# First up matrix on loan, an earlier addition in the odd layer, and last down matrices in row chunks

## The chip, the cores and the metric

One core of one Trainium2 chip runs the whole program. The metric is the device time of one execution in microseconds (us), given as the median over several runs. TensorE (PE) does the matrix products, VectorE (DVE) and ScalarE (ACT) the elementwise work, and SyncE (SP) issues nearly all loads from HBM, in the order in which they are written in its program: a load that waits holds back every load behind it.

## What is computed

Two residual layers over 256 tokens of 1024 features in float32, with a final norm. The even layer (layer 0) mixes by gated and windowed attention, the odd one (layer 1) by dilated attention and one output projection. Each layer then adds a cross-attention and a mixture of 16 experts. Cut to what matters here:

```python
for layer in range(DEPTH):                      # DEPTH = 2
    n = rms_norm(h, ln_mix[layer])
    mix = even_mixer(...) if layer % 2 == 0 else odd_mixer(...)
    h = h + mix
    h = h + cross_attention(rms_norm(h, ln_cross[layer]), rms_norm(mem, ln_mem[layer]), ...)
    h = h + hier_moe(rms_norm(h, ln_ffn[layer]), ...)
return rms_norm(h, ln_final)

# hier_moe: top-1 group of 4, top-2 experts of 4 in it
hid = silu(t @ w_gate) * (t @ w_up)             # each expert: 1024 x 512, twice
y = y + (hid * gate) @ w_down                   # and 512 x 1024
```

All 48 expert matrices of a layer, 2 MB each, are read in each layer, since some token may choose any of them.

## The kernel before

**Experts.** The 16 experts of a layer are worked off in 8 duos (0 to 7, so the eighth duo is duo 7), each with up to 64 token slots for either of its two experts. A duo has three products, called here by the code's names: ("gate", q), ("up", q) and ("down", q). Each reads two matrices of 2 MB. The order of the products is PRODUCTS (L412): gate 0, up 0, gate 1, down 0, up 1, gate 2, down 1, up 2, and so on to gate 7, up 7, down 6, down 7. PE runs them one behind the other; the two experts of a duo share the array, each on 64 of its columns.

**Weights.** Matrices arrive in `ring`, six slots of 2 MB, in the order of the products. Five of a layer's 48 have a place of their own (HELD, L422), which other tiles lend: four for the middle duos, and `early_slot`, the scratch that later holds the rows, hidden activations and selectors of the experts. EARLY names the matrix that lies there; it is loaded in two halves (`borrowed`, L662).

**When a slot is loaded again.** SP loads a matrix into a slot when PE has read what was in it (`ring_used`). For the first loads behind the first products of a layer it is finer: `load_expert` (L636) cuts a matrix into four quarters of 512 KB and issues each when PE has passed the same quarter of the product that read the slot (`quarter_used`). Of the matrices so loaded there are five, m = 7 to 11: the second of down 0, both of up 1, both of gate 2. The loads of up 7, down 6 and down 7 come in two halves each, with a semaphore for either half. For down 7 the half is one of columns (`by_half`, L691): the left 512 output features, then the right.

**The last product.** `last_down_products` (L1779) makes the left half of the output for all four row chunks of the matrices (c), counts `y_half`, waits for the right columns and makes the right half. ACT and DVE copy each half to `ysb`, and four products (`scat`) scatter the rows to the tokens; DVE adds them to `h`.

**The odd layer's output projection** is done by seven block products, called "11", "s3", "12", "s2", "s1", "s4" and "22". DVE's norm "5" (L2174) adds them to `h`: `add_left_and_first` adds all but the last, `add_out("22", ...)` adds "22" to the left columns of the second tile of 128 tokens. PE turns `h` for the next projection tile by tile (`norm`, L1337) and takes the second tile when that addition is done.

Of the kernel before, what the change touches and what calls it, by code (L numbers as in the profile page):

```python
# [19 lines left out]
ALU = mybir.AluOpType  # L20
# [3 lines left out]
P = 128  # L24
# [20 lines left out]
GROUPS = 4  # L45
# [9 lines left out]
RING = 6  # L55
# [55 lines left out]
def encoder(nc, x, mem, norm_gains, ln_final, rel_table, even_w_in, even_w_out,  # L111
# [3 lines left out]
    with ExitStack() as ctx:  # L115
# [130 lines left out]
        hidr, silur = (xg[:, FC * n:FC * (n + 1), 2, :] for n in range(2))  # L246
        kcur = a.take(TILES)
# [39 lines left out]
        unread = passing(P)  # L287
# [23 lines left out]
        down_half = sem("left_columns_of_last_down_matrices_landed")  # L311
# [109 lines left out]
        EARLY = PLACE["gate", 0]  # L421
# [169 lines left out]
        def _(sp):  # L591
# [36 lines left out]
            def experts(l):  # L628
# [7 lines left out]
                def load_expert(l, m, behind):  # L636
                    if behind in (0, 1, 3):
                        turn = (behind + 1) // 2
                        for n in range(QUARTERS):
                            if n < QUARTERS - 1:  # L640
                                sp.wait_ge(quarter_used, (QUARTERS - 1) * (3 * l + turn) + n + 1)
                            else:
                                sp.wait_ge((gate_ps, up_ps, gate_ps)[turn], l * DUOS + (1, 1, 2)[turn])
                            cols = slice(n * SLOT // QUARTERS, (n + 1) * SLOT // QUARTERS)
                            for i in (m, m + 1)[:1 if behind == 0 else 2]:
                                k = ring_index(l, i)
                                sp.dma_start(matrix(l, i)[:, cols], rows_of(i)[:, cols]).then_inc(landed[k % RING], 16)
                    elif behind not in (2, 4):
                        load(ring_index(l, m), matrix(l, m), rows_of(m))
# [41 lines left out]
                def by_half(m, n):  # L691
                    w = rows_of(m)
                    if m < MATRICES - 2:
                        cut = slice(n * SLOT // 2, (n + 1) * SLOT // 2)
                        return matrix(l, m)[:, cut], w[:, cut]
# [3 lines left out]
                for pair, first in ((MATRICES - 6, up_half), (MATRICES - 4, next_half), (MATRICES - 2, down_half)):  # L699
                    if pair == MATRICES - 2:  # L700
                        second_pass(l)
                    for n in range(2):
                        for m in (pair, pair + 1):
                            k = ring_index(l, m)
                            if n == 0:
                                sp.wait_ge(ring_used, k - RING + 1)
                            dst, src = by_half(m, n)
                            sp.dma_start(dst, src).then_inc(landed[k % RING] if n else first, 16)
# [295 lines left out]
        def _(act):  # L1004
# [95 lines left out]
            def experts(l):  # L1100
# [17 lines left out]
                def silu_of(q):  # L1118
                    x = l * DUOS + q
                    act.wait_ge(gate_ps, x + 1)  # L1120
                    if x:
                        act.wait_ge(hT_ps, x)
                    nc.scalar.activation(silu.rearrange("p c f -> p f c"), bank[0].rearrange("p (f c) -> p f c", c=FC),  # L1123
                                         ACT.Silu).then_inc(silu_sb, 1)
# [166 lines left out]
        def _(pe):  # L1291
# [341 lines left out]
            def experts(l, name):  # L1633
# [145 lines left out]
                def last_down_products():  # L1779
                    q = DUOS - 1  # L1780
                    m = PLACE["down", q]
                    pe.wait_ge(down_half, 32 * (l + 1))
                    pe.wait_ge(hT_sb, l * DUOS + q + 1)
                    pe.wait_ge(fourth_read, (GROUPS - 1) * (l + 1))
                    for f in range(2):
                        if f:
                            last.then_inc(y_half, 1)
                            matrix_in(pe, l, m)
                            matrix_in(pe, l, m + 1)
                        for c in range(FC):  # L1790
                            last = down_part(q, f, c, LAST_DOWN, last_hidT)
                    last.then_inc(y_ps, 1)
# [272 lines left out]
        def _(dve):  # L2065
# [108 lines left out]
            def norm(name, middle=lambda: None):  # L2174
# [90 lines left out]
                else:  # L2265
                    if name == "5":
                        add_left_and_first()
                    else:
                        add(at, 0)
                        add(at, 1)  # L2270
                    dve.wait_ge(ssq_act, i + 1)
                    variance(0)
                    step(rsqrt(rst, [0]))
                    for n in range(2):
                        f = 1 - n if name == "5" else n
                        if name != "5":
                            add(at, 2 + f)
                            dve.wait_ge(resid, at + 3 + f)
                        elif n:
                            add_out("22", 1, f, 2)  # L2280
                            dve.wait_ge(resid, at + 4)
                        squares(f)
                    evacuate_norm(dve, False, name)
                    step(v.tensor_tensor(sums[:, 1:2], sums[:, 1:2], sums[:, 2:3], ALU.add))
                    variance(1)
                    rsqrt(rst, [1]).then_inc(rstd_set, 1)
                    dve.wait_ge(rstd_set, i + 1)
# [252 lines left out]
            def experts(l):  # L2540
# [9 lines left out]
                def hidden(q):  # L2550
# [3 lines left out]
                    if x:  # L2554
                        dve.wait_ge(hT_ps, x)
                    v.tensor_tensor(hid.rearrange("p c f -> p f c"), bank[1].rearrange("p (f c) -> p f c", c=FC),  # L2556
                                    silu.rearrange("p c f -> p f c"), ALU.mult).then_inc(hid_sb, 1)
# [242 lines left out]
```

## Time and profile before

| what | us |
|---|---|
| median of 3 runs | 986.41 |
| the three runs | 986.41, 991.2, 986.0 |
| the profiled execution's own time | 992.08 |
| its span, first to last instruction | 990.2 |
| PE busy in the span | 951.9 |
| DVE busy | 395.9 |
| ACT busy | 196.6 |

The span is 1.9 us shorter than the execution's time. PE is busy for 96% of the span, so the time is PE's work and the 38 us in which it has none. The order of stages along the span is: layer 0's mixer and cross-attention (to 203 us), its experts (to 425), the odd layer's mixer (to 713) and cross-attention (to 757), its experts (to 981), the final norm.

### The profile page before, as it was taken

How to read it: one execution, taken by the hardware profiler on the slowest of the kernel's cores; microseconds unless marked ns; L12 is line 12 of the kernel's file. 1: busy time of each engine (PE TensorE's matmuls, PEld its weight loads, DVE VectorE, ACT ScalarE, POOL GpSimd, SP SyncE). 2: the span in 40 equal slices, each digit the busy share in tenths (PEclk: the TensorE clock that was granted, in tenths of full speed). 3: DMA queues.
4: the chain of work that ended last, by engine and by line, in shares of the span. 5: the costliest groups of instructions: out<-in, count | busy, mean ns of one | idle time of the engine just before them, and what ended most of it. 6: DMA issues, size and time to landing. Idle time of an engine off the chain costs nothing. (4 is left out here: it accounts for less than half of the span.)

```text
span 990.2 us, 12419 instructions
## 1 busy us (share of the span) xinstructions
PE 951.9 (96%) x4968; PEld 590.6 (60%) x4968; DVE 395.9 (40%) x861; ACT 196.6 (20%) x392; POOL 11.1 (1%) x21
## 2 busy tenths in 40 slices
PE   8999999999989999999999999999999998999986
PEld 5568558563333333388999999998475433333322
DVE  3325423332121212167766666656644312121205
ACT  3005403022212221111011110110122221212102
POOL 1020000000000000000000000000000000000000
PEclk8999999989999999999999999999999999999988
DMA  9794294449999999999766656753693599999992
GB/s 339 281 353 143 85 376 176 153 156 356 416 430 427 428 424 417 378 274 246 199 178 156 162 150 151 213 194 137 274 424 121 204 395 431 427 429 426 418 376 92
DMA packets 118199, 282.55 MB, mean 285 GB/s; under 512 B 4598, under 2 KB 82758, under 8 KB 106120
## 3 DMA queue, kind: packets, MB, share of 16 engines
q1 hardware_dynamic: 116704, 278.18, 76.5%
q0 software_dynamic: 1168, 3.40, 1.0%
q8 instruction: 34, 0.56, 0.2%
q10 hardware_dynamic: 280, 0.31, 0.1%
q14 instruction: 13, 0.11, 0.0%
HBM read 280.76 MB, written 1.11 MB: 285 GB/s over the span
## 5 line engine op out<-in xcount | busy, mean ns | idle before, releaser
L1306 PE MATMUL banks<-ring,scratch 128*64 128x512 f32 (+2 forms) x1696 | 427.6, 573 | 16.2 <-DMA ring<-expert_w_up_in 8.0
L1306 PEld LDWEIGHTS banks<-ring,scratch 128*64 128x64 f32 (+1 forms) x1696 | 162.0, 148 | 225.5 <-issue 224.2
L1306 PE MATMUL banks<-late,ring 128*128 128x256 f32 (+1 forms) x704 | 119.6, 330 | 0.8 <-ACT late L851 0.7
L1006 ACT ACTIVATE scratch<-banks 128x512 f32<-128x512 f32 (+4 forms) x84 | 58.0, 702 | 282.9 <-PE banks L1309 194.0
L1306 PEld LDWEIGHTS banks<-late,ring 128*128 128x128 f32 x704 | 107.4, 191 | 11.0 <-issue 1.6
L2580 DVE TENSOR_SCALAR scratch<-banks 32x1024 f32<-32x1024 f32 x28 | 34.2, 1223 | 191.7 <-PE banks L1306 191.5
L1306 PE MATMUL banks<-scratch 128*128 128x128 f32 (+5 forms) x492 | 110.6, 391 | 0.0
L1306 PEld LDWEIGHTS banks<-scratch 128*128 128x128 f32 (+2 forms) x492 | 60.7, 173 | 42.2 <-issue 38.0
L1306 PE MATMUL banks<-ring,late 128*128 128x512 f32 (+3 forms) x288 | 82.8, 442 | 1.0 <-DVE late L2337 1.0
L1306 PE MATMUL banks<-scratch,ring 128*128 128x128 f32 (+1 forms) x464 | 71.0, 311 | 0.9 <-DMA ring<-xkv_w_in 0.9
L1306 PEld LDWEIGHTS banks<-scratch,ring 128*128 128x128 f32 x464 | 64.7, 196 | 6.4 <-DMA ring<-xkv_w_in 2.0
L1306 PEld LDWEIGHTS banks<-ring,late 128*128 128x128 f32 x288 | 49.2, 190 | 30.8 <-issue 24.9
L2556 DVE TENSOR_TENSOR scratch<-banks,scratch 128x512 f32<-128x512 f32 x16 | 16.9, 1055 | 111.3 <-PE banks L1306 111.3
L1306 PE MATMUL banks<-late,scratch 128*128 128x128 f32 (+2 forms) x384 | 58.2, 306 | 0.0
L1306 PEld LDWEIGHTS banks<-late,scratch 128*128 128x128 f32 (+1 forms) x384 | 45.8, 187 | 0.4
L1006 ACT ACTIVATE late<-banks 128x384 f32<-128x384 f32 (+2 forms) x15 | 6.4, 424 | 144.7 <-PE banks L1306 144.7
L2703 DVE TENSOR_TENSOR late<-banks,late 128x384 f32<-128x384 f32 (+1 forms) x42 | 19.1, 454 | 33.2 <-PE banks L1306 33.2
L1306 PE MATMUL banks<-scratch,late 128*128 128x192 f32 (+2 forms) x144 | 31.7, 362 | 0.0
L2681 DVE TENSOR_TENSOR scratch<-ring,scratch 128x1536 f32<-128x1536 f32 (+1 forms) x21 | 31.1, 1482 | 0.1
L2104 DVE TENSOR_TENSOR h<-banks,h 128x512 f32<-128x512 f32 x20 | 13.6, 690 | 34.7 <-PE banks L1306 34.4
L1123 ACT ACTIVATE scratch<-banks 128x512 f32<-128x512 f32 x16 | 17.1, 1071 | 52.0 <-PE banks L1306 52.0
L1306 PEld LDWEIGHTS banks<-scratch,late 128*128 128x128 f32 x144 | 24.3, 190 | 4.3 <-issue 3.6
(213 smaller groups left out, 679.8 us busy)
## 6 DMA issues: line engine op xcount, KB each, us to landing
ring<-expert_w_up_in SPq DMA_DIRECT2D x22, 2048.0 KB, 16.5
ring<-expert_w_down_in SPq DMA_DIRECT2D x22, 2048.0 KB, 13.8
ring<-expert_w_gate_in SPq DMA_DIRECT2D x20, 2048.0 KB, 15.2
ring<-odd_w_in_in SPq DMA_DIRECT2D x72, 512.0 KB, 6.5
ring<-expert_w_down_in SPq DMA_DIRECT2D x16, 1024.0 KB, 13.4
ring<-xkv_w_in SPq DMA_DIRECT2D x4, 2048.0 KB, 11.7
scratch<-expert_w_gate_in SPq DMA_DIRECT2D x4, 2048.0 KB, 10.7
ring<-expert_w_up_in SPq DMA_DIRECT2D x16, 512.0 KB, 8.1
```

What stands on the lines that cost most here:

```text
L1006: return nc.scalar.activation(dst, src, ACT.Copy)
L1123: nc.scalar.activation(silu.rearrange("p c f -> p f c"), bank[0].rearrange("p (f c) -> p f c", c=FC), ACT.Silu).then_inc(silu_sb, 1)
L1306: return giving_back(nc.tensor.matmul(dst, lhsT, rhs, start=start, stop=stop))
L2104: v.tensor_tensor(r, b[:, :], r, ALU.add).then_inc(resid, 1)
L2556: v.tensor_tensor(hid.rearrange("p c f -> p f c"), bank[1].rearrange("p (f c) -> p f c", c=FC), silu.rearrange("p c f -> p f c"), ALU.mult ...
L2580: last = v.tensor_scalar(dst, src, 1.0, None, ALU.mult)
L2681: v.tensor_tensor(out, plus, minus, ALU.subtract).then_inc(w_sums, 1)
L2703: last = v.tensor_tensor(to[:, 0:cols], b, plus, ALU.add)
```

## The change

- EARLY is the first up matrix (m = 2) in place of the first gate matrix (m = 0). Both gate 0 matrices then lie in the ring, and of up 0 only the second. So the quarters of gate 0 free two slots and those of up 0 one: SP loads m = 7 and 8 behind gate 0, and m = 9 behind up 0. ScalarE writes silu of duo 0 to a place of its own (`silur`), since up 0 still reads `early_slot`.
- Norm "5" on DVE takes the sum of squares of the right columns and the addition of "22" ahead of the inverse roots, which are made for both tiles at once, behind the scaling of the norm's chunks.
- The two matrices of down 7 arrive in four chunks of rows each (512 KB, 4 KB a partition), with a semaphore for each of the first three. PE makes both column halves of a chunk before the next chunk, and counts `y_half` just ahead of the last two products.

```diff
-        EARLY = PLACE["gate", 0]
+        EARLY = PLACE["up", 0]
...
-                    if behind in (0, 1, 3):
+                    if behind in (0, 2, 3):
                         turn = (behind + 1) // 2
...
-                            for i in (m, m + 1)[:1 if behind == 0 else 2]:
+                            for i in (m, m + 1)[:1 if behind == 2 else 2]:
...
-                    elif behind not in (2, 4):
+                    elif behind not in (1, 4):
...
-                    cut = slice(n * 512, (n + 1) * 512)
-                    return (v.rearrange("p (c n) -> p c n", c=FC)[:, :, cut] for v in (matrix(l, m), w))
+                def by_part(m, n, parts):
+                    rows = slice(n * SLOT // parts, (n + 1) * SLOT // parts)
+                    return matrix(l, m)[:, rows], rows_of(m)[:, rows]
...
-                    for n in range(2):
+                    parts = len(first) + 1
+                    for n in range(parts):
                         for m in (pair, pair + 1):
...
-                    pe.wait_ge(down_half, 32 * (l + 1))
                     pe.wait_ge(hT_sb, l * DUOS + q + 1)
-                    pe.wait_ge(fourth_read, (GROUPS - 1) * (l + 1))
-                    for f in range(2):
-                        if f:
-                            last.then_inc(y_half, 1)
+                    for c in range(FC):
+                        if c < FC - 1:
+                            pe.wait_ge(down_chunk[c], 32 * (l + 1))
+                        else:
                             matrix_in(pe, l, m)
                             matrix_in(pe, l, m + 1)
-                        for c in range(FC):
+                        for f in range(2):
                             last = down_part(q, f, c, LAST_DOWN, last_hidT)
+                            if c == FC - 1 and f == 0:
+                                last.then_inc(y_half, 1)
...
                     if name == "5":
                         add_left_and_first()
+                        squares(1)
+                        add_out("22", 1, 0, 2)
+                        dve.wait_ge(resid, at + 4)
+                        squares(0)
+                        evacuate_norm(dve, False, name)
+                        both_roots()
```

SP's queue at the start of layer 0's experts, first as it was: the quarters of the second down 0 matrix, then those of both up 1 matrices.

```order
L647 DMA ring<-expert_w_down_in 128x1024 [waits quarters_of_first_duo_used] x3
L647 DMA ring<-expert_w_down_in 128x1024 [waits gate_products_in_psum]
L647 DMA ring<-expert_w_up_in 128x1024 [waits quarters_of_first_duo_used]
L647 DMA ring<-expert_w_up_in 128x1024
...
L647 DMA ring<-expert_w_up_in 128x1024 [waits up_products_in_psum]
L647 DMA ring<-expert_w_up_in 128x1024
L647 DMA ring<-expert_w_gate_in 128x1024 [waits quarters_of_first_duo_used]
```

And as it is now (helper lines moved from L647 to L651).

```order
L651 DMA ring<-expert_w_down_in 128x1024 [waits quarters_of_first_duo_used]
L651 DMA ring<-expert_w_up_in 128x1024
...
L651 DMA ring<-expert_w_down_in 128x1024 [waits gate_products_in_psum]
L651 DMA ring<-expert_w_up_in 128x1024
L651 DMA ring<-expert_w_up_in 128x1024 [waits quarters_of_first_duo_used] x3
L651 DMA ring<-expert_w_up_in 128x1024 [waits up_products_in_psum]
L651 DMA ring<-expert_w_gate_in 128x1024 [waits quarters_of_first_duo_used]
```

The quarters of the first up 1 matrix moved from behind up 0 to behind gate 0, one product earlier; the loads from gate 2 on stand where they stood.

PE at the end of layer 0's experts, before: down 7 (eight products for each column half) and the scatter products. The names in brackets are semaphores; weights_landed0 and 5 tell of the right columns.

```order
L1306 MATMUL banks<-ring,scratch 64x512 [waits fourth_scatter_added,hidden_transposed_in_sbuf,left_columns_of_last_down_matrices_landed]
L1306 MATMUL banks<-ring,scratch 64x512 x7
L1306 MATMUL banks<-ring,scratch 64x512 [waits weights_landed0,weights_landed5]
L1306 MATMUL banks<-ring,scratch 64x512 x7
L1306 MATMUL banks<-scratch 128x256 [waits second_tile_of_output_in_sbuf,first_tile_of_output_in_sbuf]
```

And now.

```order
L1307 MATMUL banks<-ring,scratch 64x512 [waits chunk0_of_last_down_matrices_landed,hidden_transposed_in_sbuf]
L1307 MATMUL banks<-ring,scratch 64x512 x3
L1307 MATMUL banks<-ring,scratch 64x512 [waits chunk1_of_last_down_matrices_landed]
L1307 MATMUL banks<-ring,scratch 64x512 x3
L1307 MATMUL banks<-ring,scratch 64x512 [waits chunk2_of_last_down_matrices_landed]
L1307 MATMUL banks<-ring,scratch 64x512 x3
L1307 MATMUL banks<-ring,scratch 64x512 [waits weights_landed0,weights_landed5]
L1307 MATMUL banks<-ring,scratch 64x512 x3
L1307 MATMUL banks<-scratch 128x256 [waits second_tile_of_output_in_sbuf,first_tile_of_output_in_sbuf]
```

Four products instead of eight stand behind the last wait for a load, and two instead of eight between the end of the left half and the first scatter product.

DVE in norm "5", before: the addition of "s4", the roots of the first tile (one of the three equal turns is shown), the squares of the right columns, the addition of "22".

```order
L2143 TENSOR_TENSOR h<-banks,h 128x512 [waits block_product_in_psum,vector_step_done]
L2194 TENSOR_SCALAR var<-ssq 128x1 [waits tile0_squares_summed]
L2085 TENSOR_SCALAR seed<-var 128x1 [waits vector_step_done]
L2090 SCALAR_TENSOR_TENSOR tmp<-seed,var 128x1 [waits vector_step_done]
L2092 SCALAR_TENSOR_TENSOR roots<-tmp,seed 128x1 [waits vector_step_done]
...
L2190 ISA nrm,ssq<-h 128x512 [waits vector_step_done]
L2190 ISA ssq 128x1
L2143 TENSOR_TENSOR h<-banks,h 128x512 [waits block_product_in_psum,vector_step_done]
```

And now.

```order
L2145 TENSOR_TENSOR h<-banks,h 128x512 [waits block_product_in_psum,vector_step_done]
L2192 ISA nrm,ssq<-h 128x512
L2192 ISA ssq 128x1
L2145 TENSOR_TENSOR h<-banks,h 128x512 [waits block_product_in_psum,vector_step_done]
L2192 ISA nrm,ssq<-h 128x512 [waits residual_updated]
```

The eight steps of the root stand behind the scaling of the chunks now, and the addition of "22" has only one sum of squares between itself and "s4".

## Rows read from the trace of the kernel before

**Rows 1.** The page: busy time of PE, and DMA queues.

```profile
span 990.2 us, 12419 instructions
...
PE 951.9 (96%) x4968; PEld 590.6 (60%) x4968; DVE 395.9 (40%) x861; ACT 196.6 (20%) x392; POOL 11.1 (1%) x21
...
q8 instruction: 34, 0.56, 0.2%
```

**Rows 2.** Who PE waited for: us in total, times, longest us.

```profile
PE banks L1306 <- DMA ring<-expert_w_up_in: 8.0, 4, 2.7
PE banks L1306 <- issue: 6.7, 5, 4.9
PE banks L1306 <- DMA ring<-expert_w_down_in: 1.9, 1, 1.9
PE banks L1309 <- DVE h L2143: 1.8, 1, 1.8
```

**Rows 3.** PE in order of time, both expert stages: start, length, work [idle before, releaser].

```profile
278.93 7.09 PE L1306 MATMUL banks<-ring,scratch 128*64 128x512 f32 x32 [2.61 <-DMA ring<-expert_w_up_in]
...
859.05 7.09 PE L1306 MATMUL banks<-ring,scratch 128*64 128x512 f32 x32 [1.31 <-DMA ring<-expert_w_up_in]
```

**Rows 4.** Layer 0's experts by stretch: PE, PEld, DVE, ACT, POOL, clock, DMA share, GB/s.

```profile
227.00:238.00 11.00, 11.00 (x54) 3.80 (x50) 2.51 (x10) 1.43 (x2) 0.00 (x0) 1.00 0.86 277
238.00:255.00 17.00, 16.96 (x85) 6.46 (x86) 0.76 (x2) 6.21 (x20) 0.00 (x0) 1.00 1.02 410
258.00:405.00 147.00, 142.78 (x650) 51.49 (x648) 28.78 (x35) 27.11 (x41) 0.00 (x0) 1.00 1.00 425
407.00:417.00 10.00, 8.75 (x42) 2.64 (x38) 3.63 (x4) 3.80 (x5) 0.00 (x0) 1.00 1.06 376
```

**Rows 5.** SP in order of time: issues of expert loads, 225 to 262 and 775 to 806.

```profile
225.27 5.48 SPq L647 DMA_DIRECT2D ring<-expert_w_down_in  x4
232.13 6.09 SPq L647 DMA_DIRECT2D ring<-expert_w_up_in  x8
240.65 6.72 SPq L647 DMA_DIRECT2D ring<-expert_w_gate_in  x8
254.56 1.19 SPq L595 DMA_DIRECT2D ring<-expert_w_down_in  x2
...
805.02 1.19 SPq L595 DMA_DIRECT2D ring<-expert_w_down_in  x2
```

**Rows 6.** Single loads, us to landing: issued at 757.38, 262.29 and 775.73.

```profile
ring<-expert_w_down_in SPq DMA_DIRECT2D x1, 2048.0 KB, 7.7
ring<-expert_w_up_in SPq DMA_DIRECT2D x1, 2048.0 KB, 16.5
ring<-expert_w_down_in SPq DMA_DIRECT2D x1, 512.0 KB, 3.6
```

**Rows 7.** The chain that ended last, start and us: a load of up 2.

```profile
812.75 16.80 DMA ring<-expert_w_up_in
```

**Rows 8.** End of layer 0's experts in order of time: PE, then its weight loads, DVE.

```profile
408.50 7.25 PE L1306 MATMUL banks<-ring,scratch 128*64 128x512 f32 x32
...
412.10 0.20 PEld L1306 LDWEIGHTS banks<-ring,scratch 128*64 128x64 f32 x4 [0.82 <-DMA ring<-expert_w_down_in]
...
415.80 1.40 DVE L2586 COPY scratch<-banks 32x512 f32<-32x512 f32 x2 [1.11 <-PE banks L1306]
...
417.65 3.65 PE L1306 MATMUL banks<-ring,scratch 128*64 128x512 f32 x16 [1.90 <-DMA ring<-expert_w_down_in]
...
421.24 3.71 PE L1306 MATMUL banks<-scratch 128*128 128x256 f32 x10
```

**Rows 9.** Norm "5" in order of time: DVE, then PE.

```profile
710.31 0.69 DVE L2143 TENSOR_TENSOR h<-banks,h 128x512 f32<-128x512 f32 x1
712.22 0.15 DVE L2194 TENSOR_SCALAR var<-ssq 128x1 f32<-128x1 f32 x1 [1.22 <-ACT nrm L1028]
...
714.73 0.69 DVE L2143 TENSOR_TENSOR h<-banks,h 128x512 f32<-128x512 f32 x1
```

**Rows 10.** The same stretch on PE.

```profile
712.68 1.04 PE L1309 MATMUL banks<-cst,h 128*128 128x128 f32 x8
715.48 1.09 PE L1309 MATMUL banks<-cst,h 128*128 128x128 f32 x8 [1.76 <-DVE h L2143]
```

**Rows 11.** End of layer 1's experts on PE, in order of time.

```profile
945.61 6.08 PE L1306 MATMUL banks<-ring,scratch 128*64 128x512 f32 x16 [4.93 <-issue]
...
966.68 10.52 PE L1306 MATMUL banks<-ring,scratch 128*64 128x512 f32 x48
```

**Rows 12.** The place in layer 0 that answers to 945.61, on PE.

```profile
389.86 3.65 PE L1306 MATMUL banks<-ring,scratch 128*64 128x512 f32 x16
```

**Rows 13.** Layer 1's experts by stretch, columns as in rows 4.

```profile
940.00:952.00 12.00, 7.07 (x23) 2.33 (x22) 1.03 (x2) 0.38 (x1) 0.00 (x0) 0.72 1.01 418
```

More of the change, by code:

```diff
@@ L246, in encoder, with silu_of_duo @@
         hidr, silur = (xg[:, FC * n:FC * (n + 1), 2, :] for n in range(2))
+        def silu_of_duo(q):
+            return silu if q else silur
         kcur = a.take(TILES)
@@ L286, in encoder @@
         tokno = passing(1)
-        unread = passing(P)
+        unread = rbc[:, 0:P]
+        assert taken[0] <= FC * P
         lnf = xkT[1].rearrange("p j m -> p (j m)")
@@ L310, in encoder @@
         next_half = sem("first_chunks_of_next_to_last_down_matrices_landed")
-        down_half = sem("left_columns_of_last_down_matrices_landed")
+        down_chunk = [sem(f"chunk{c}_of_last_down_matrices_landed") for c in range(FC - 1)]
         mem_in = sem("mem_loaded")
@@ L689, in experts @@
                         load_expert(l, m, ring_index(l, m) - W_MOE[l] - RING)
[L691 to L695, printed above, removed]
-                    cut = slice(n * 512, (n + 1) * 512)
-                    return (v.rearrange("p (c n) -> p c n", c=FC)[:, :, cut] for v in (matrix(l, m), w))
-                for pair, first in ((MATRICES - 6, up_half), (MATRICES - 4, next_half), (MATRICES - 2, down_half)):
+                def by_part(m, n, parts):
+                    rows = slice(n * SLOT // parts, (n + 1) * SLOT // parts)
+                    return matrix(l, m)[:, rows], rows_of(m)[:, rows]
+                for pair, first in ((MATRICES - 6, [up_half]), (MATRICES - 4, [next_half]), (MATRICES - 2, down_chunk)):
                     if pair == MATRICES - 2:
                         second_pass(l)
-                    for n in range(2):
+                    parts = len(first) + 1
+                    for n in range(parts):
                         for m in (pair, pair + 1):
@@ L706, in experts @@
                                 sp.wait_ge(ring_used, k - RING + 1)
-                            dst, src = by_half(m, n)
-                            sp.dma_start(dst, src).then_inc(landed[k % RING] if n else first, 16)
+                            dst, src = by_part(m, n, parts)
+                            sp.dma_start(dst, src).then_inc(landed[k % RING] if n == parts - 1 else first[n], 16)
             def second_pass(l):
@@ L1122, in silu_of @@
                         act.wait_ge(hT_ps, x)
[L1123 removed]
+                    nc.scalar.activation(silu_of_duo(q).rearrange("p c f -> p f c"), bank[0].rearrange("p (f c) -> p f c", c=FC),
                                          ACT.Silu).then_inc(silu_sb, 1)
@@ L2270, in norm @@
                         add(at, 1)
[L2271 to L2276, printed above, removed]
+                        dve.wait_ge(ssq_act, i + 1)
+                        variance(0)
+                        step(rsqrt(rst, [0]))
+                        for f in range(2):
                             add(at, 2 + f)
                             dve.wait_ge(resid, at + 3 + f)
[L2279 to L2287, printed above, removed]
+                            squares(f)
+                        evacuate_norm(dve, False, name)
+                        step(v.tensor_tensor(sums[:, 1:2], sums[:, 1:2], sums[:, 2:3], ALU.add))
+                        variance(1)
+                        rsqrt(rst, [1]).then_inc(rstd_set, 1)
+                        dve.wait_ge(rstd_set, i + 1)
                     if name in SCALED:
@@ L2556, in hidden @@
                     v.tensor_tensor(hid.rearrange("p c f -> p f c"), bank[1].rearrange("p (f c) -> p f c", c=FC),
-                                    silu.rearrange("p c f -> p f c"), ALU.mult).then_inc(hid_sb, 1)
+                                    silu_of_duo(q).rearrange("p c f -> p f c"), ALU.mult).then_inc(hid_sb, 1)
                 gate_selectors(0)
```

## The prediction, made before the result was known

> **What bounds the kernel now.** I read the page first, then the list of whom PE waited for, PE's timeline, and the loads of the stretches that this points to. PE works in 951.9 of 990.2 us [rows 1], and its products are the same after the change. So a gain can only come out of the 38 us in which PE stands, and the reader should look for the idle time in brackets at the end of a PE row. Four groups matter. Loads of up matrices: 8.0 us in four waits [rows 2], two in each layer, ahead of up 2 (2.61 in layer 0) and ahead of up 3 (1.31) [rows 3]; layer 1 has 2.75 and 1.31. The last down matrices: 1.90, in layer 0 alone [rows 8]. The addition of "22": 1.8 [rows 2, 10]. And 4.93 us of "issue", once, in layer 1 [rows 11]. The change touches the first three.
>
> The loads decide up 2 and up 3 because the queue is full from 258 us on: 425 GB/s over 147 us [rows 4]. In such a stretch a product can start sooner only if the bytes ahead of it were moved sooner, and that is possible where the queue stood partly empty: from 227 to 238 us it moved 277 GB/s, while with quarters queued it moves 410 [rows 4]. That is 11 x (410 - 277) = 1.46 MB, or 3.6 us at 410, not used.
>
> **The loan.** With both gate 0 matrices in the ring, SP issues eight quarters from 225.3 on instead of four, and four instead of eight behind up 0 [rows 5]. Eight quarters (4.19 MB at 410 GB/s) take 10.2 us, from 227.2 to 237.4; the four behind up 0 to 242.5; the eight behind gate 1, all issued by 247.4, to 252.8. The hole at 227 is filled. But the next load, the first of down 1, is not issued before 254.56 [rows 5], since its slot is read by down 0, which PE does not reach sooner. So the queue now stands empty there, and a matrix that is issued into an empty queue lands 7.7 us later [rows 6]: 262.3. Three more follow at 425 GB/s, 4.93 us each, and the second of up 2 lands at 277.1. Before it was issued at 262.29 and landed 16.5 later, at 278.8 [rows 6]. The gain is 1.7 to 1.8 us out of 3.6: half of the hole only moves. In layer 1 the same: 805.02 [rows 5] + 7.7 + 3 x 4.93 = 827.5 against 812.75 + 16.8 = 829.55 [rows 7], a gain of 2.1. What is left of the wait ahead of up 2 is about 0.7. The wait of 1.31 ahead of up 3 stays: PE comes 1.8 sooner, and so do the loads behind it in the full queue. The bounds per layer are 0 (the second hole costs as much as the first) and 2.61 or 2.75 (the wait goes wholly); I take 1.8 and 2.1, as they come from two measured landings. The silu to another place is the same instruction, and the second half of the loaned matrix is now needed 7 us later than before: both cost nothing.
>
> **The last down matrices, loads.** The halves of columns move at 376 GB/s [rows 4]; whole rows of 4 KB are what the quarters have, 410. Four matrices' halves (4.19 MB) need 11.1 us now and 10.2 as chunks, so the last chunk lands 0.9 sooner than 417.5, and 1.8 sooner again by the loan: 414.8. PE began down 7 at 412.10, after 0.16 us of waiting for the left columns (the 32 records from 408.50 took 7.25 [rows 8], like ones 7.09 [rows 3]). Without that and 1.8 sooner it begins at 410.15 and comes to the fourth chunk 3 x 1.75 later, at 415.4. It waits for none. That takes 1.90 + 0.16 = 2.05 us away in layer 0 (bounds: 1.5, if the last chunk lands 0.5 late, and 2.05). In layer 1 there was no such wait: the 48 product records ran in 10.52 without a pause [rows 11], so nothing is gained there. SP issues eight loads in place of four; they stand behind loads that are still landing, which hides them.
>
> **The last down matrices, copies.** Here the change costs. Before, the copies of the left half (1.40 us on DVE [rows 8]) ran beside the 3.65 us of the right half. Now two products, 0.87 us, lie between the end of the left half and the scatter, so 1.40 - 0.87 = 0.53 shows, with start and restart some 0.8. The right half's copies are then covered by the first two scatter products (half of the 3.71 us from 421.24 on [rows 8]). I take +0.8 in each layer, bounds 0.5 and 1.5.
>
> **Norm "5".** "s4" is added by 711.0; then DVE waits for ScalarE's sum, makes one root, sums squares, and adds "22" only at 714.73 [rows 9], though PE ended "22" and went on to the first tile at 712.68 [rows 10]. Now DVE sums squares from 711.0 to 711.8, waits for "22" (about 712.9), adds it by 713.6; PE takes the second tile at 713.65 instead of 715.48. Both roots are made later, behind the scaling, but they are wanted only by the attention scores, behind the next projection. The gain is 1.8 (bounds 1.5 and 1.9).
>
> **Sum.** Layer 0: -1.8 - 2.05 + 0.8 = -3.05. Layer 1: -1.8 - 2.1 + 0.8 = -3.1. Together -6.15 us: the profiled execution's 992.08 would become 985.9. That execution is 5.7 above the median of the runs, and I carry the difference over: 986.41 - 6.15 = **980.3**. What can be told from no change is about 0.5%, 4.9 us.
>
> **Rivals.** (a) *The short runs have no pause in layer 1.* The pause of 4.93 [rows 11] is followed by 6.08 for a product that takes 3.65 in layer 0 [rows 12], at a granted clock of 0.72 in that stretch [rows 13]: 7.36 in all. Without it PE would catch up with the loads and wait 2.05 at down 7 as in layer 0, so a run without the pause would take 992.08 - 7.36 + 2.05 = 986.8, near 986.0 and 986.41, while 991.2 is near the profiled one. Then the change takes 2.05 more: 978.2. For it speaks the size of the gap between the runs; against it, that the same program should pause alike each time.
> (b) *The moved hole costs as much as the old one.* Then 3.9 are lost from the sum: 984.2. For it speaks that the new hole is as long (252.8 to some 256); against it the landing of 7.7.
> (c) *Slower: PE's jump over the second pass pauses in layer 0 as well.* The pause stands where PE jumps over code that it does not run; the page shows code being loaded in 34 packets beside the weights [rows 1]. Layer 0's like jump costs nothing [rows 12]. The change adds and drops a few waits in PE's program; if that moved layer 0's jump to where its target is not yet loaded, 7.36 are added: 987.6. It ends slower than before once the pause exceeds the 6.15 gained. The Trainium skill (Runtime: NRT & Kernel Launch, section Instruction fetch mechanics) says that a taken jump whose target lies outside the loaded blocks has to wait for that block; the pause in one layer and not in the other agrees with it. The other way round, layer 1's pause could vanish: 972.9.
> (d) *Chunks of 512 KB pay a fixed cost each.* If each took the 3.6 us of a quarter alone in the queue [rows 6], eight would take 28.8 instead of 10.2 and PE would wait some 18 us in layer 0: about 1000. The Trainium skill (DMA: Bandwidth & Descriptors, section Bandwidth) advises batches of 1 MiB or more, which speaks against this cut. The rows say otherwise for a full queue: 410 GB/s with such quarters against 376 with 1 MB halves of short rows [rows 4].
>
> **How the numbers follow.** Chances: the sum 0.47, (a) 0.24, (b) 0.16, (c) 0.07 and its reverse 0.04, (d) 0.02. The forecast's own range, from the bounds, is 978.8 to 982.6. The range for 8 in 10 takes in most of (a) and of (b): 977.4 to 984.6. Faster by over 0.5% means below 981.5: six sevenths of the sum's chance, (a), and the reverse of (c): 0.68. Within 0.5%: the rest of the sum, (b), (c): 0.30. Slower: 0.02.
>
> **What would show it.** Right: 410 GB/s from 228 to 252 us, then a dip at 253 to 257; a wait of 0.5 to 1 ahead of up 2 and still 1.3 ahead of up 3; no wait for down matrices in layer 0; about 0.8 ahead of the first scatter product of each layer; no wait for DVE ahead of the second tile in norm "5". Wrong: a wait ahead of up 2 near 2.6, a wait at a chunk of down 7, or "issue" pauses of several us at other places than 940.

## The result, and the profile after

The changed kernel takes 984.42 us (median of 20 runs, 981.87 to 990.1) against 989.2 us for the kernel before on the same chips (median of 20 runs, 985.1 to 992.71). These medians lie 4.8 us apart; the ratio over all these runs is 0.9964, with a 95% interval of 0.995 to 0.9978: 3.6 us less, at least 2.2 and at most 4.9. The forecast was 6.15 us less, so the direction came out as forecast and the size did not.

Runs of one kernel lie up to 8 us apart. A part that is worth 1 or 2 us is therefore read here as the length of a stage, counted on PE from the first product of gate 0 of its layer. That this matters is seen at once. The profiled span of after is 981.9 us against 990.2, a difference of 8.3. But 4.67 of it lie ahead of layer 0's experts, which the change doesn't touch: gate 0 starts at 218.62 against 223.29. In the execution of before, the clock granted from 206.4 to 213.3 us was half; in that of after it was full all through the longer stretch that holds the same products. The router's product and the one behind it took 4.82 and 9.46 us in before, 3.80 and 7.11 in after, which is 3.4 of the 4.67:

The stretch from 206.4 to 213.3 us of the kernel before (PE, PEld, DVE, ACT, POOL busy, granted clock, DMA share, GB/s).

```profile
206.40:213.30 6.90, 6.90 (x18) 4.29 (x18) 3.19 (x28) 4.28 (x4) 0.00 (x0) 0.51 0.47 154
```

The stretch of the kernel after that holds the same products.

```profile
200.00:218.60 18.60, 16.86 (x98) 12.44 (x98) 9.45 (x52) 7.20 (x11) 0.00 (x0) 1.00 0.42 144
```

Now the list of whom PE waited for, after (us in total, times, longest); it answers to [rows 2].

```profile
PE banks L1307 <- DMA ring<-expert_w_up_in: 7.2, 4, 2.2
PE banks L1307 <- issue: 6.3, 3, 5.1
PE banks L1307 <- DVE scratch L2589: 1.5, 2, 0.7
```

Two rows are gone: the 1.9 for down matrices and the 1.8 for the addition of "22". One is new: 1.5 for the copies of the left half (DVE, L2589), in two waits. The row that should have lost most, the up matrices, went from 8.0 to 7.2. PE in order of time, after (start, length, work, idle before and its releaser): up 2 and up 3 of layer 0, then of layer 1.

```profile
273.42 7.09 PE L1307 MATMUL banks<-ring,scratch 128*64 128x512 f32 x32 [2.21 <-DMA ring<-expert_w_up_in]
...
303.16 7.09 PE L1307 MATMUL banks<-ring,scratch 128*64 128x512 f32 x32 [1.69 <-DMA ring<-expert_w_up_in]
...
819.60 7.09 PE L1307 MATMUL banks<-ring,scratch 128*64 128x512 f32 x32 [1.27 <-DMA ring<-expert_w_up_in]
...
849.69 7.09 PE L1307 MATMUL banks<-ring,scratch 128*64 128x512 f32 x32 [2.04 <-DMA ring<-expert_w_up_in]
```

Waits of 2.21 and 1.27 are left ahead of up 2, where about 0.7 was forecast, and ahead of up 3 the wait grew from 1.31 [rows 3] to 1.69 and 2.04. Counted from gate 0, up 2 started 0.84 and 2.08 sooner than in the profile of before, up 3 only 0.46 and 1.35. The rows of norm "5" (no idle time ahead of either tile; the 16 records are both), of the end of layer 0's experts, and of the pause and the end in layer 1 answer to [rows 10], [rows 8] and [rows 11]. PE of the kernel after, in order of time:

```profile
706.30 2.14 PE L1310 MATMUL banks<-cst,h 128*128 128x128 f32 x16
```

```profile
403.37 10.79 PE L1307 MATMUL banks<-ring,scratch 128*64 128x512 f32 x48
414.89 3.68 PE L1307 MATMUL banks<-scratch 128*128 128x256 f32 x10 [0.72 <-DVE scratch L2589]
```

```profile
936.44 6.17 PE L1307 MATMUL banks<-ring,scratch 128*64 128x512 f32 x16 [5.11 <-issue]
...
957.60 10.52 PE L1307 MATMUL banks<-ring,scratch 128*64 128x512 f32 x48
968.85 3.68 PE L1307 MATMUL banks<-scratch 128*128 128x256 f32 x10 [0.73 <-DVE scratch L2589]
```

So three terms of the sum (the loads of down 7, the copies, norm "5") came about as forecast, and the loan did not. The queue shows where it went. The first 35 us from the start of gate 0 in layer 0, of before and then of after, and stretches of after:

```profile
223.30:258.30 35.00, 34.96 (x171) 12.66 (x172) 9.03 (x36) 11.40 (x25) 0.00 (x0) 1.00 0.97 368
```

```profile
218.60:253.60 35.00, 34.96 (x171) 12.64 (x172) 9.06 (x36) 11.38 (x25) 0.00 (x0) 1.00 0.96 371
...
228.00:249.00 21.00, 20.96 (x106) 7.96 (x104) 1.05 (x1) 6.16 (x19) 0.00 (x0) 1.00 1.02 405
249.00:253.00 4.00, 4.00 (x22) 1.29 (x18) 2.87 (x3) 2.03 (x2) 0.00 (x0) 1.00 0.64 200
```

The hole of 227 to 238 us is filled, and a new one of 200 GB/s stands at 249 to 253, as forecast. But in the whole 35 us the queue moved 368 GB/s before and 371 after (layer 1: 321 and 326): 0.1 to 0.2 MB more, 0.2 to 0.4 us of loading. The hole moved whole, not by half.

### The profile page after: what moved, and what is told of

Its sections match the earlier page's. It is cut to its first block, busy times and chain, and to the rows that moved or that the text cites. A ratio compares the mean times of both kernels' runs of the same rounds, so it can differ in the third digit from the quotient of the medians.

```text
span 981.9 us, 12424 instructions
## 1 busy us (share of the span) xinstructions
PE 947.7 (97%) x4968; PEld 587.8 (60%) x4968; DVE 395.2 (40%) x860; ACT 196.5 (20%) x392; POOL 11.1 (1%) x21
## 4 chain that ended last, share of the span: by engine, by line
PE 88%; DMA 8%; DVE 2%; issue 1%; ACT 1%; SPq 0%; DVEq 0%
PE banks L1307 81%; DMA ring<-expert_w_up_in 7%; PE banks L1310 4%; PE banks L1702 2%; DMA ring<-xkv_w_in 1%; ACT late L852 0%; DVE scratch L2589 0%; ACT nrm L1052 0%; DVE mx L2298 0%; DVE nrm L2240 0%; DVE nrm L2306 0%; DVE scratch L2501 0%; DVE tmp L2092 0%; DVE late L845 0%; DVE late L2340 0%
```

## The experiments

A ratio is always one to the kernel before on the same chip.

**The three parts alone.** Each takes its hunks of the change and leaves the others out.

```diff
# e1: the loan
-        EARLY = PLACE["gate", 0]
+        EARLY = PLACE["up", 0]
-                    if behind in (0, 1, 3):
+                    if behind in (0, 2, 3):
# e2: norm "5"
                         add_left_and_first()
+                        squares(1)
+                        add_out("22", 1, 0, 2)
...
# e3: the row chunks
-                    for n in range(2):
+                    parts = len(first) + 1
+                    for n in range(parts):
```

> The kernel before with the loan alone: the first up matrix lies in early_slot, norm "5" and the halves of down 7 are as before. Theory (the loan was over-sized): the profile shows what the changed kernel shows, a wait of about 2.2 us ahead of up 2 and 1.7 ahead of up 3 in layer 0, about 1.3 and 2.0 in layer 1; from the first product of gate 0 to the first of up 3 it takes 0.5 us less than before in layer 0 and 1.2 less in layer 1; in layer 0 down 7 still waits 1.5 to 2 us for its right columns; together 1.5 to 2 us less than before. Rival (the loan is worth the forecast 3.9, and the other two parts take the rest back): 1.8 and 2.1 less up to up 3, waits of 0.7 ahead of up 2 and 1.3 ahead of up 3, together 3.9 less.

> The kernel before with the new order of norm "5" alone. Theory: no wait for DVE ahead of the second tile on PE, 1.8 us less between the first turning product of norm "5" and the first product of the next projection, and nothing else moves: 1.8 us less in all. Rival (the roots, made later, come too late for the attention scores): the 1.8 come back as a wait of PE for DVE behind the next projection, and the total is that of before.

> The kernel before with the row chunks of down 7 alone. Theory: in layer 0 the wait of 1.90 (and 0.16) for the last down matrices goes, or 0.5 of it is left at the fourth chunk, since without the loan the loads come later; 0.7 appears ahead of the first scatter product in either layer; so 0.8 to 1.4 less in layer 0, 0.7 more in layer 1, together 0.1 to 0.7 less. Rival (smaller loads pay a fixed cost each): PE waits at three or four chunks, 1 us or more each, and the total is longer than before.

The ratios are 0.999 (0.9963 to 1.0016), 0.9969 (0.9942 to 0.9995) and 0.9998 (0.9969 to 1.0026): only norm "5" shows in the time. Its rows, PE in the run with norm "5" alone:

```profile
706.99 2.14 PE L1309 MATMUL banks<-cst,h 128*128 128x128 f32 x16
709.49 0.67 PE L1306 MATMUL banks<-late,ring 128*128 128x256 f32 x2 [0.36 <-ACT late L851]
```

From the first turning product to the next projection it takes 2.50 where it took 4.26. The projection starts 1.76 sooner, and no wait came back. The row chunks alone, PE:

```profile
415.45 1.96 PE L1303 MATMUL banks<-scratch 128*128 128x256 f32 x6 [0.72 <-DVE scratch L2584]
```

Counted from the start of down 7 to the scatter, layer 0 took 8.01 in that run where it took 9.14 before; layer 1 took 7.77 where it took 6.96. So the chunks give 1.1 in one layer and cost 0.8 in the other, 0.3 in all. The loan alone leaves the wait for down 7 as it was; PE:

```profile
419.34 3.65 PE L1310 MATMUL banks<-ring,scratch 128*64 128x512 f32 x16 [1.89 <-DMA ring<-expert_w_down_in]
```

In it up 3 started 85.01 and 84.30 after gate 0, where before had 85.00 and 85.30. My theory had expected 0.5 and 1.2 less than before; layer 0 showed nothing of it, layer 1 1.0. But the runs *without* the loan (norm "5" alone, chunks alone) started up 3 at 84.36 and 84.93 in layer 0, 84.30 and 84.16 in layer 1, as early as those with it. What I had read off the two profiles as a gain of 0.5 and 1.2 (0.46 and 1.35 by the starts above) was mostly the scatter of single executions. That led to the second theory: the loan is worth about nothing here, since the first load of down 1 is issued 31.28 us after the start of gate 0 in every run that loads it whole, and what stands ahead of it in the queue hardly matters.

**Is it the hole?** If it is, closing the second hole should bring the loan's gain to light. So the two matrices of down 1 also come in quarters, each behind a row chunk of down 0 (e5). The same without the loan is e10, and the changed kernel without the loan is e9.

```diff
# e5, on the changed kernel
-                    if behind in (0, 2, 3):
+                    if behind in (0, 2, 3, 5):
-                                sp.wait_ge((gate_ps, up_ps, gate_ps)[turn], l * DUOS + (1, 1, 2)[turn])
+                                sp.wait_ge((gate_ps, up_ps, gate_ps, y_ps)[turn], l * DUOS + (1, 1, 2, 1)[turn])
...
                             last = down_part(q, f, c, (3, 4), hidT)
+                        if q == 0 and c < FC - 1:
+                            last.then_inc(quarter_used, 1)
# e9: all of the change but the hunks of e1; e10: e9 with the edit of e5
```

> The changed kernel, and the two matrices of down 1 are loaded in quarters too, each issued when PE has passed a row chunk of down 0, whose two slots they take. Theory (the loan gains nothing because the first load of down 1 is issued 31.28 us after the start of gate 0 whatever stands ahead of it, lands 7.75 to 8.4 later even with the queue empty, and 4.9 per matrix follow): with the quarters issued from 26 us on the hole closes, the second of up 2 lands about 53 us after the start of gate 0 in place of 53.7 to 54.7, the second of up 3 at 82.7 in place of 84.4, and either layer is 1.5 to 2 us shorter: 3 to 4 us less than the changed kernel, about 981. Rival (the up matrices are bound by all the bytes ahead of them since the start of the layer): the landings move by less than 0.5, and the time is that of the changed kernel.

> The changed kernel without the loan: the first gate matrix in early_slot as before, norm "5" and the row chunks of down 7 as changed. Theory (the loan gains nothing in this kernel): the last quarter behind gate 1 lands 1.6 to 2 us later than in the changed kernel, counted from the start of gate 0 (34.3 to 34.6 in place of 32.3 to 32.9), but the first of down 1 lands 8.1 to 8.4 after its issue at 31.28 in place of 7.75 to 8.25, the second of up 3 at 84 to 85, and the time is that of the changed kernel within 0.5 us a layer. Rival (the loan gains what the changed kernel's profile shows against before, 0.5 and 1.2): 1.7 us longer than the changed kernel.

> The changed kernel without the loan, and with the quarters behind down 0. Theory (the loan's 1.6 to 2 us are real in the queue and were lost in the second hole; with that hole closed they show): the quarters of down 1 land 1.6 to 2 us later than in the run with both, at 45 in place of 42.5 to 43.4 us after the start of gate 0, and so do up 2 and up 3: the second of up 3 at 84 to 84.5, no better than in the changed kernel; 3 to 4 us longer than the run with both. Rival (the loan is worth nothing at all, with or without the hole): the quarters land as in the run with both, and the time is that run's, about 980.

The changed kernel without the loan has the ratio 0.9967 (0.9946 to 0.9988), that of the changed kernel is 0.9964: the loan makes no difference in the time. With the second hole closed as well as the first the ratio is 0.9925 (0.99 to 0.9949), and with the second closed but the first open 0.9969 (0.9947 to 0.9992). The interval of e5 overlaps the other two only at its edge (0.9946 to 0.9949): either hole alone hides the other. The queue, 35 us from the start of gate 0 in layer 0, first with both closed (e5), then without the loan (e10):

```profile
227.80:262.80 35.00, 34.96 (x171) 12.66 (x172) 9.00 (x36) 11.38 (x25) 0.00 (x0) 1.00 1.01 394
```

```profile
218.90:253.90 35.00, 34.96 (x171) 12.64 (x172) 9.07 (x36) 11.38 (x25) 0.00 (x0) 1.00 0.98 371
```

394 against 371 GB/s over 35 us is 0.8 MB, 1.9 us of loading; in layer 1 it is 355 against 330, 2.0 us. PE has it. The table gives the start of up 3, in us from the start of gate 0, each the difference of two starts in the timeline:

| runs | layer 0 | layer 1 |
|---|---|---|
| no loan: before, e2, e3, e9 | 85.00, 84.36, 84.93, 84.64 | 85.30, 84.30, 84.16, 84.30 |
| loan: after, e1, e4, e6, e7 (the last three below) | 84.54, 85.01, 84.55, 84.31, 84.51 | 83.95, 84.30, 84.23, 84.15, 84.15 |
| second hole closed, no loan: e10 | 85.11 | 84.34 |
| loan and second hole closed: e5, e8 (below) | 83.11, 84.17 | 81.77, 82.23 |

The means of the first two rows are 84.73 and 84.58, and 84.52 and 84.16: the loan is worth 0.15 and 0.36 us by itself, while the runs of one row lie up to 1.1 apart, so neither can be told from nothing. On top of the closed second hole it is worth 2.0 and 2.6 by e5, and 0.9 and 2.1 by e8, in whose layer 0 one load came late (below). The forecast of 1.8 and 2.1 was about the right size for a kernel whose second hole is closed, and that is not this one.

**The copies.** In down 7 the left columns of the last two chunks go ahead of the right ones (e6).

```diff
-                        for f in range(2):
-                            last = down_part(q, f, c, LAST_DOWN, last_hidT)
...
+                        if c < FC - 2:
+                            for f in range(2):
+                                down_part(q, f, c, LAST_DOWN, last_hidT)
+                        else:
+                            last = down_part(q, 0, c, LAST_DOWN, last_hidT)
+                    last.then_inc(y_half, 1)
+                    for c in (FC - 2, FC - 1):
+                        last = down_part(q, 1, c, LAST_DOWN, last_hidT)
```

> The changed kernel, and in down 7 the left columns of the third and fourth chunk are made ahead of the right columns of both, so that four products instead of two stand between the end of the left half and the scatter. Theory (the 0.72 ahead of the scatter is what two products of 0.87 us together leave of the copies' 1.40): it goes in both layers. The fourth chunk is wanted 0.9 us sooner, and in layer 0 it lands 0.2 before its use in the changed kernel: so up to 0.7 is waited for loads there. Layer 0 the same as the changed kernel or 0.3 shorter, layer 1 0.7 shorter: 0.7 to 1 less in all. Rival (the 0.72 is the semaphore's way and the start of the copy, not the length of the copies): 0.7 stays ahead of the scatter in both layers.

PE in that run, the end of layer 0 and of layer 1:

```profile
411.78 2.79 PE L1307 MATMUL banks<-ring,scratch 128*64 128x512 f32 x12 [0.60 <-DMA ring<-expert_w_down_in]
414.50 3.71 PE L1307 MATMUL banks<-scratch 128*128 128x256 f32 x10
...
957.37 10.52 PE L1307 MATMUL banks<-ring,scratch 128*64 128x512 f32 x48
967.82 3.71 PE L1307 MATMUL banks<-scratch 128*128 128x256 f32 x10
```

No wait for the copies is left. Two more products would have covered a slow start of the copies as well, so it is a row of the changed kernel that tells their length from their start. DVE in layer 0 of after, where the scatter began at 414.89:

```profile
413.34 1.40 DVE L2589 COPY scratch<-banks 32x512 f32<-32x512 f32 x2 [3.79 <-PE banks L1307]
```

Of the 1.55 us from the start of the copies to the scatter they ran for 1.40, so their length was the cause. In layer 0 of e6 0.60 of the wait turned into one for the fourth chunk. From down 7 to the scatter layer 1 takes 6.96 again, layer 0 7.79 in place of 8.03. The 1.0 us of both layers is too little to tell in the time: the ratio is 0.9975 (0.9955 to 0.9994), that of the changed kernel 0.9964.

**The pause in layer 1** was behind two of the rivals. Counted in PE's program (its records in order, with the part that is jumped over added), the jump over the second pass is instruction 3346 in layer 0 of the changed kernel and its target 3651; in layer 1 they are 8112 and 8417. PE's code comes in packets of 16 KB [rows 1], in the experts one for every 256 instructions or so. The last one ahead of the jump was asked for when PE loaded the weights of instruction 3277 in layer 0, 374 ahead of the target, and of 7845 in layer 1, 572 ahead. The jump itself took 455 ns in layer 0 of the changed kernel and 6177 in layer 1 (its two records: shortest, median and longest in ns, then the first and the last start in us):

```profile
L1849 PEldq COMPARE_BRANCH  x2: 455/3316/6177, 383.6 to 930.1; - x2
```

So PE's program was made longer ahead of layer 1's jump: with work (e4, the three products that keep PE busy, cut into 24), and with instructions that never run (e7, in the part that layer 0's jump leaps over).

```diff
# e4
-                    for _ in range(n):
-                        mm(bank[3][:, :], ident, cst[:, :], True, True)
+                    for i in range(8 * n):
+                        mm(bank[3][:, 0:64], ident, cst[:, 0:64], True, True)
# e7
-                    pe.wait_ge(s["step"], 8 * EXPERTS)
+                    for _ in range(1 if l else 130):
+                        pe.wait_ge(s["step"], 8 * EXPERTS)
```

> The changed kernel with PE's program 84 instructions longer ahead of layer 1's experts: the three products of 512 columns that keep PE busy while it waits for the router's mask are cut into 24 products of 64 columns; nothing that is computed changes. Theory (the pause in layer 1 is the loading of PE's code: in the trace of the changed kernel the jump stands 25 instructions or so ahead of the point from which the block with its target would have been asked for): the pause of 5.11 us at the jump goes, so does the half clock behind it (6.17 us for a product that takes 3.65 in layer 0), the jump takes 0.5 us as in layer 0, and no wait for down 7 takes its place, since the loads then stand to PE as in layer 0: 7.6 us less than the changed kernel, about 977. Rival 1 (the pause has another cause in layer 1): it stays at 5.1, and the time is that of the changed kernel. Rival 2 (PE catches up with the loads): the pause goes, but waits of 2 us or more for down matrices take its place, 5 us less.

> The changed kernel with 65 instructions that are never run, put behind the loop of layer 0's second pass, which PE jumps over: all PE's code behind them lies 65 instructions further on, and nothing that is run is changed. Theory (the pause at layer 1's jump comes from where the jump's target lies against what has been loaded): no pause there and no half clock behind it, as in the run with the cut products, and without that run's 3.3 and 2.5 us of longer idle products and 17 us at half clock; layer 0's jump still has its target 60 instructions inside what is loaded, and takes 0.5; 7 to 7.6 us less than the changed kernel, about 977. Rival 1 (the longer work ahead of the experts, not the shift of the code, took the pause away in that run): the pause of 5.1 is back. Rival 2: layer 0's jump, whose distance grows by 65, now pauses instead: the time is that of the changed kernel.

PE of e4 and then of e7 at the jump of layer 1, where 5.11 of idle time and a product of 6.17 stood:

```profile
941.90 0.38 PE L1310 MATMUL banks<-cst,scratch 128*128 128x128 f32 x2
942.21 3.65 PE L1307 MATMUL banks<-ring,scratch 128*64 128x512 f32 x16
```

```profile
935.17 0.66 PE L1310 MATMUL banks<-cst,scratch 128*128 128x128 f32 x4
935.76 9.66 PE L1307 MATMUL banks<-ring,scratch 128*64 128x512 f32 x44
```

The pause is gone in both, and nothing that runs was changed in e7, whose jumps took 466 and 434 ns:

```profile
L1849 PEldq COMPARE_BRANCH  x2: 434/450/466, 385.5 to 930.4; - x2
```

The last code ahead of the jump was now asked for 370 instructions ahead of the target in either run. The other profiles agree: in all twelve, the jump took 0.37 to 0.47 us where the target lay some 360 to 450 instructions past that point, and 5.9 to 6.2 where it lay some 560 to 580 past. From gate 0 to the scatter layer 1 takes 195.62 in e7 where it took 203.11, 7.5 less, and no wait for down matrices came instead. The ratio of e7 is 0.9913 (0.9891 to 0.9935). That of e4 is 0.9965 (0.994 to 0.999), no gain at all, where I had expected 977 us: the 24 cut products cost what the pause had. PE of after and then of e4, the products that keep it busy:

```profile
756.37 3.76 PE L1307 MATMUL banks<-cst 128*128 128x512 f32 x4
...
760.64 1.10 PE L1307 MATMUL banks<-cst 128*128 128x512 f32 x2
```

```profile
759.35 7.07 PE L1307 MATMUL banks<-cst 128*128 128x64 f32 x32
...
767.03 3.65 PE L1307 MATMUL banks<-cst 128*128 128x64 f32 x16
```

The same number of columns takes 10.7 in place of 4.9, and from gate 0 of layer 0 to gate 0 of layer 1 it is 553.96 in place of 547.12, 6.8 longer. The clock has a part in it: it was granted at 0.50 from 758.0 to 775.1 us in e4, and from 753.8 to 760.6 in after.

**All three together** (e8: the edits of e5, e6 and e7 on the changed kernel).

> The changed kernel with all three: the quarters behind down 0, the left columns first in down 7's last two chunks, and the 65 instructions that are never run. Theory: the gains add, since the loads come 1.7 us sooner and so cover the fourth chunk's earlier use: 3 to 4, 1.4, and 7 to 7.6 less, together 11.5 to 13 less than the changed kernel, about 972. Rival (without the pause PE catches up with the loads at the end of layer 1, and what the other two gain there becomes waits): 8 to 9 less, about 975.

It takes 975.65 us against 987.57, a ratio of 0.9875 (0.9855 to 0.9896), and beats both kernels. Against the changed kernel that is 0.9%, 8.8 us, which is what the rival expected, not the 11.5 to 13 of the theory. PE of that run, up 3 of layer 0 and the last chunk of layer 1:

```profile
303.18 8.78 PE L1307 MATMUL banks<-ring,scratch 128*64 128x512 f32 x32 [2.77 <-DMA ring<-expert_w_up_in]
...
958.14 2.79 PE L1307 MATMUL banks<-ring,scratch 128*64 128x512 f32 x12 [1.05 <-DMA ring<-expert_w_down_in]
```

In layer 1 PE now waits 1.05 for the fourth chunk, as the rival said. In layer 0 a load that took 6.44 behind the one ahead of it, in place of 4.89, cost the gain of the quarters in this execution, and the product behind that wait took 8.78 in place of 7.09, with the granted clock at 0.50 from 303.7 to 307.1.

## Why the prediction was wrong, step by step

- **The loan (forecast 1.8 and 2.1, measured 0.15 and 0.36): the step that failed.** It said: "262.3. Three more follow at 425 GB/s, 4.93 us each, and the second of up 2 lands at 277.1. Before it was issued at 262.29 and landed 16.5 later, at 278.8." This sets a computed landing against a measured one, and the measured one holds a delay that the computed one leaves out. The trace of before had it. The first of down 1 landed 8.40 after its issue there, the second 6.18 behind it, and only then came steps of 4.75 and 4.90. Set beside what I took for the time after, 7.7 and then 4.93, the gain was at most 8.4 - 7.7 = 0.7 in the first landing; the 6.18 came again as 5.99. In layer 1 the two profiles seem to bear the forecast out, since the second of up 2 landed 2.08 sooner (the working's own figures give 2.04, not 2.1). That was luck: the first of down 1 landed 9.8 after its issue in that one execution of before, but 8.1 to 8.9 in the three other runs without the loan that load it whole, and 7.8 to 8.0 in the five with the loan. The row to read was this one, the first load of down 1 in layer 0, before and then after (us to landing):

```profile
ring<-expert_w_down_in SPq DMA_DIRECT2D x1, 2048.0 KB, 8.4
```

```profile
ring<-expert_w_down_in SPq DMA_DIRECT2D x1, 2048.0 KB, 7.7
```

  The load was already almost as late as into an empty queue; no byte ahead of it that was moved sooner could make it land much sooner.
- **"The wait of 1.31 ahead of up 3 stays"** failed with it: 1.69 and 2.04. From the second load of up 2 to that of up 3 the queue takes six steps. In before they took 29.36 in either layer, all of them near 4.9; in after one step took 5.26 in layer 0 and 5.76 in layer 1 (see the last section), and the six 29.75 and 30.09. That is the growth of the wait, 0.38 and 0.73.
- **Down 7, loads and copies (forecast -1.25 and +0.8).** Measured between down 7 and the scatter -1.1 and +0.8, with 0.72 and 0.73 ahead of the scatter for the 0.8 that was forecast. These two terms held, and the row of the copy beside e6 shows that its length is the cause. One size in them was off: the chunks moved at 387 GB/s (402 to 412 us of after), not at 410, and it was enough. That the loan is needed for the fourth chunk was not so: e3 has no wait there, e9 0.5.
- **Norm "5" (forecast 1.8)**: 1.76, in after and alone.
- **The sum** with the loan at its measured size is 0.5 + 1.1 - 0.8 + 1.76 = 2.6 less, inside the measured 2.2 to 4.9; the forecast 6.15 is outside.
- **Rival (b)**, that the moved hole costs as much as the old one, is what happened. It was given 0.16. What spoke for it was the length of the new hole; what spoke against it, the landing of 7.7, was the number that it should have been worked out from. Its price of 3.9 was about right (3.4). That the 984.2 it gave lies beside the measured 984.42 is partly luck: it starts from 986.41, the median of three runs of before, which is 2.8 below that of all 20. As a change it foretold 2.25 less, and 3.6 (2.2 to 4.9) was measured.
- **Rival (a)** fell: the profiled execution of after took 983.83, among the shorter ones, and has the pause.
- **Rival (c)** had the mechanism right and the occasion wrong. The pause does hang on where the jump's target lies against the code loaded so far (e4, e7), but the change moved layer 1's jump by two instructions only, from 8114 to 8112, and layer 0's by one. The rule it cited, of the Trainium skill (Runtime: NRT & Kernel Launch, section Instruction fetch mechanics), a taken branch whose target lies outside the current two pages of 16 KiB, 256 instructions each, has to wait, agrees: jumps to targets some 360 to 450 instructions past the point where the last code was asked for took 0.4 to 0.5 us, those to targets 560 to 580 past it paused. The same section gives PE room for 2048 instructions; if PE loaded as far ahead as that, no jump here would pause, and the runs speak for the two pages.
- **Rival (d)** fell: with the chunks alone (e3) no wait for a chunk is listed, and the 48 products around them took 10.77 where layer 1 has 10.52. The advice of the Trainium skill (DMA: Bandwidth & Descriptors, section Bandwidth) to move 1 MiB or more at a time finds no support in this full queue.

## What to carry to other kernels

When loads are issued as slots come free, filling a hole early in the queue can be worth next to nothing if another hole comes before the load that the waiting engine needs: follow the queue from the fill to that load, and ask of the first load behind the last hole how late it lands after its own issue. Compare a landing computed step by step with one computed in the same steps for the kernel before, never with a measured one; and where a term rests on one execution's landing, look for the same load in the other layer. A pause of an engine that waits for nothing at a jump may be moved away by instructions that never run.

## What the runs showed that I had not expected

- **The loading of PE's code shows in the weights.** In a full queue one 2 MB load lands 4.89 us behind another. In ten traces (before, after, e1 to e8), among the loads issued in the first 90 us of either layer's experts, 29 such steps were over 5 us (to 6.44), and each landed 2.0 to 6.4 us behind a 16 KB packet of PE's code, which come some 25 to 30 us apart. Moving the code moved them. In the five traces with a long step near up 2 in layer 1 and unmoved code, the packet came 57 to 58 us after gate 0 and the long step landed at 59.5 to 64.6; in e4 and e7 the packet came at 48 and the step landed at 54.6 and 49.7. Why some packets cost nothing stays open. A packet of after in that place, from 822.5 to 824.5 us (packets, MB, share of 16 engines):

```profile
q8 instruction: 1, 0.02, 3.2%
```

- **Half clock came with the pause.** Behind the 5.11 the granted clock was 0.50 for 6.8 us (934.7 to 941.5 in the profile of after), which is the 1.2 GHz level, and the product took 6.17 in place of 3.65. Without the pause (e4, e7, e8) it was not granted down there, so the pause of 5.11 was worth 7.5 (203.11 less 195.62).
